# Sums of decay logs as two one-pass products on split logs, in a hybrid mixer and mixture-of-experts layer

## The chip, the cores and the metric

The kernel runs on one core of a Trainium2 chip. The metric is the device time of one execution in microseconds (us). Five engines share the work: TensorE (PE, with its weight loads PEld), VectorE (DVE), ScalarE (ACT), GpSimd (POOL) and SyncE (SP), which issues the transfers.

## The reference, cut to what matters

One layer over 512 latent tokens and 256 context tokens: a normalisation, one input projection, four token mixers side by side, gates and an output projection, then a top-2 mixture of 32 experts. The change lies in the second mixer, a state-space scan in chunks of 128 positions, for 8 heads in 2 groups and 2 directions. Within a chunk it needs, for every pair of positions, the exponential of the sum of the decay logs `dt * a` between them:

```python
a_cs = jnp.cumsum((dt * a).reshape(b, nc, SSM_CHUNK, h), axis=2)
...
seg = a_cs[:, :, :, None, :] - a_cs[:, :, None, :, :]
lmat = jnp.exp(jnp.where(tri, seg, -jnp.inf))
scores = jnp.einsum("bcihn,bcjhn->bcijh", cc, bc) * lmat
y_diag = jnp.einsum("bcijh,bcjhp->bcihp", scores, xd)
```

## The kernel before

All steps of the program up to the experts stand in one list, which `timeline()` (line 67) writes out. Each engine walks the same list in order and does its own part of each step, so the order on every engine is fixed by hand; engines meet through semaphores. Results of TensorE go to eight banks, and `bank_plan()` (line 185) says which step uses which bank; a step that reuses a bank waits until the last reader has read it.

The scan has, for each chunk c (0 to 3) and group g (0, 1), five steps: `G` (the products of B and C), `seg` with direction d = 0, `seg` with d = 1, `yoff` and `y`. I write seg(c,g,d) for one of the 16 seg steps. `side()` in the timeline strews these steps between the large products of the gates and branch projections (`gate` and `proj`, lines 951 to 975) and the steps of the attention heads (`S`: scores of two heads, `T`: transposes of one, `O`: values of two). Attention is used up when chunk 1 ends, so chunks 2 and 3 lie between gates and projections alone.

A seg step goes through four engines:

- POOL (line 1985) writes `Am[:, d]`, a 128x512 block: the triangle of ones in the constants `CT`, times the decay log of each of the four heads in a group (`dta`). It may overwrite the block as soon as the product of the group before has read it.
- TensorE (line 883) multiplies a strict triangle of `CT` with that block, in float32: the sums of the logs, 128x512.
- ACT (line 1270) takes the exponential into `E[:, d]`; reading frees the bank.
- DVE (line 1674) multiplies `E` with the masked `G` product (`Gm`, lines 1665 to 1668), and the step `y` uses it.

In chunks 0 and 1 the steps G, seg, seg, yoff and y all use bank 7; in chunks 2 and 3 a seg with d = 1 uses bank 5 and G and y bank 3. The weights of the gates and projections are split into a high and a low part of type float32r: `split_hi` on ACT (line 1119, tile `ring_hi`) and `split_lo` on DVE (line 1403, tile `ring_lo`); a product is then three passes. In the trace every ACT instruction has line 1107, most products have line 671, and most two-operand DVE instructions have line 1386, since helpers issue them.

The places of the list that the prediction speaks of, from line 101 on:

```python
("S", 7), ("G", 0, 0), ("proj", 3, 5), ("T", 13), ("seg", 0, 0, 0), ("gate", 3, 6)
("S", 10), ("seg", 0, 1, 0), ("proj", 2, 0), ("T", 19), ("seg", 0, 1, 1), ("gate", 2, 1)
("S", 15), ("seg", 1, 1, 0), ("proj", 2, 5), ("T", 29), ("seg", 1, 1, 1), ("gate", 2, 6)
("proj", 2, 7), ("seg", 2, 0, 0), ("seg", 2, 0, 1), ("gate", 0, 0)
("seg", 2, 1, 0), ("proj", 0, 1), ("seg", 2, 1, 1), ("gate", 0, 2)
("proj", 0, 4), ("seg", 3, 1, 0), ("seg", 3, 1, 1), ("gate", 0, 5)
```

Of the kernel before, what the change touches and what calls it, by code (L numbers as in the profile page):

```python
# [287 lines left out]
def build(nc, xT, ctxT, adaw, stream, consts, cossin, dft, cols, rows, wv, wrt, umap, wa, wb, w2, h2d, ybuf, gfin, out):  # L288
# [3 lines left out]
    def at(name, off, shape, dt=F32):  # L292
        return nc.alloc_sbuf_tensor_at(name, shape, dt, offset=BASE + off)
# [21 lines left out]
    fodd = at("fodd", 57344, [P, 2, 256])  # L315
    V = at("V", 65536, [P, 2, NCH * 256])
    E = at("E", 65536, [P, 2, S])
    Am = at("Am", 65536 + 4096, [P, 2, S])
    pads = at("pads", 73728, [P, 2, 772])
    acc = at("acc", 73728 + 6176, [P, 2, 772])  # L320
    th = at("th", 73728 + 12352, [P, 2, 772])
# [21 lines left out]
    zs = at("zs", 149696, [P, NCH, S])  # L343
    xs = at("xs", 157888, [P, 6, S])
    btm = at("btm", 157888 + 12288, [P, 6, P])
    cs = at("cs", 173248, [P, 2, S])
    xd = at("xd", 173248, [P, 2, S])
    H = at("H", 177344, [P, KD, S])
# [89 lines left out]
    def bk(b, n=1):  # L438

        return psum[:, b:b + n, :].rearrange("p b n -> p (b n)")  # L440
# [21 lines left out]
    dt_abs, dt_exp, dta_ready, ea_ready, wdd_ready, cds_ready = map(sem, "dt_abs dt_exp dta_ready ea_ready wdd_ready cds_ready".split())  # L462
    z_tanh, fodd_ready = sem("z_tanh"), sem("fodd_ready")
    smax_ready, exp_done, prob_ready = sem("smax_ready"), sem("exp_done"), sem("prob_ready")
    xdd_ready, am_ready, xd_ready = map(sem, "xdd_ready am_ready xd_ready".split())
    m_ready, gm_ready, y_done, ysq_done, ystd, ynorm_done = map(sem, "m_ready gm_ready y_done ysq_done ystd ynorm_done".split())
    bhi_ready, blo_ready = sem("bhi_ready"), sem("blo_ready")
    gate_done, merge_done = sem("gate_done"), sem("merge_done")
# [69 lines left out]
    def job_full(eng, s):  # L538
        b, n = plan[s]
        eng.wait_ge(full[b], n)  # L540

    def job_read(eng, s):

        b, n = plan[s]
        eng.wait_ge(empty[b], n)
# [123 lines left out]
    def _(pe):  # L669
        def mm(out, lhsT, rhs, start, stop):  # L670
            return nc.tensor.matmul(out, lhsT, rhs, start=start, stop=stop)  # L671
# [75 lines left out]
        for s in steps:  # L747
# [130 lines left out]
            elif k0 == "seg":  # L878
                c, g, d = s[1:]
                b = claim(pe, s)  # L880
                pe.wait_ge(am_ready, 2 * (2 * c + g) + d + 1)
                m = C_GT if d == 0 else C_LT
                mm(bk(b), CT[:, m:m + P], Am[:, d, :], True, True).then_inc(full[b], 1)
            elif k0 == "yoff":
                c, g = s[1:]
                b = claim(pe, s)
# [217 lines left out]
    def _(act):  # L1104
        t = Tally(act)
        def A(out, in_, f, **kw):
            return nc.scalar.activation(out, in_, f, **kw)  # L1107
# [8 lines left out]
        for k in range(NCC * 2):  # L1116
            A(sq[:, KD + k, :], hcx[:, 2 * k:2 * k + 2, :].rearrange("p a n -> p (a n)"), ACT.Square).then_inc(*t(sq_ready))

        def split_hi(i):

            x = split_tiles[i]
            arrived(act, x)
            if hi_before[x]:
                released(act, hi_before[x])
            A(hi_place(x), place(x), ACT.Copy).then_inc(*t(hi_ready))
            t.settle()

        for s in steps:
# [133 lines left out]
            elif k0 == "seg":  # L1262
                c, g, d = s[1:]
                b, _n = plan[s]
                job_full(act, s)
                if 2 * c + g == 0:
                    job_full(act, ("F", 3))
                else:
                    job_full(act, ("y", (2 * c + g - 1) // 2, (2 * c + g - 1) % 2))
                A(E[:, d, :], bk(b), ACT.Exp).then_inc(*t(empty[b], plan[s][1]))  # L1270
            elif k0 == "ynorm":
                act.wait_ge(y_done, 8)
                for c in range(NCH):
# [102 lines left out]
    def _(v):  # L1376
# [94 lines left out]
        for s in steps:  # L1471
# [173 lines left out]
            elif k0 == "st":  # L1645
# [10 lines left out]
                else:  # L1656
# [3 lines left out]
                            hb(cds[:, c, d, :], HD), ALU.mult))  # L1660
                    TT(dst, ytmp[:, 0, :], bk(b)[:, 0:256], ALU.add).then_inc(*t(empty[b], plan[s][1]))
            elif k0 == "G":
                job_full(v, s)
                if s[1:] == (0, 0):
                    link(TT(Gm[:, 0, :], bk(b)[:, 0:P], CT[:, C_LE:C_LE + P], ALU.mult))
# [288 lines left out]
    def _(g_):  # L1954
# [7 lines left out]
        for s in steps:  # L1962
            k0 = s[0]
            t.settle()
            if k0 == "st":
                d, k = s[1:]
                c = st_chunk[d][k]
                if s == ("st", 0, 0):
                    g_.wait_ge(wdd_ready, 1)
                    job_read(g_, ("z", 3))  # L1970
                else:
                    job_full(g_, st_prev[s])
                job_read(g_, ("xtr", c))
                G_.tensor_tensor(xdd[:, :].rearrange("p (h n) -> p h n", h=8),  # L1974
                                 xs[:, c, :].rearrange("p (h n) -> p h n", h=8),
                                 hb(wdd[:, c, d * 8:d * 8 + 8], HD), ALU.mult).then_inc(*t(xdd_ready))
            elif k0 == "seg":
                c, g, d = s[1:]
                if (c, g) == (0, 0):
                    job_full(g_, ("F", 3))  # L1980
                    g_.wait_ge(rope_ready, 5)
                else:
                    job_full(g_, ("seg", (2 * c + g - 1) // 2, (2 * c + g - 1) % 2, d))
                m = C_LE if d == 0 else C_GE
                G_.tensor_tensor(Am[:, d, :].rearrange("p (h n) -> p h n", h=4),
                                 CT[:, m:m + P].unsqueeze(1).to_broadcast([P, 4, P]),
                                 hb(dta[:, c, d * 8 + g * 4:d * 8 + g * 4 + 4], P), ALU.mult).then_inc(*t(am_ready))
                if g == 0:
                    if c:
                        job_full(g_, ("y", c - 1, 1))  # L1990
                    G_.tensor_tensor(xd[:, d, :].rearrange("p (h n) -> p h n", h=8),
                                     xs[:, c, :].rearrange("p (h n) -> p h n", h=8),
                                     hb(dtv[:, c, d * 8:d * 8 + 8], HD), ALU.mult).then_inc(*t(xd_ready))
# [199 lines left out]
```

## Time and profile before

| | us |
|---|---|
| median of 3 runs | 1240.94 (1236.69 to 1243.14) |
| the profiled execution | 1238.36 |
| its span | 1236.5 |
| TensorE busy | 1120.7 |
| VectorE busy | 562.1 |
| ScalarE busy | 312.0 |
| GpSimd busy | 125.7 |
| mean granted TensorE clock | 0.969 |

The span is the time from the first to the last instruction of the profiled execution; 1.86 us of its device time lie around it. The first seg step starts at 397 us of the span, the last ends at 605 us. Busy time of an engine is a sum over instructions; what a wait costs is read from the stretch in which it lies.

### The profile page before, as it was taken

The numbers are of one execution on the slowest core, as the hardware profiler recorded it, in microseconds if no ns is written. First come the engines' busy times: TensorE is split into PE (matmuls) and PEld (weight loads), VectorE is DVE, ScalarE is ACT, GpSimd is POOL, SyncE is SP. The second block draws the span as 40 slices with busy tenths as digits, with TensorE's granted clock in tenths as the row PEclk, the third lists the DMA queues.
The fourth block names the chain that finished last, engine by engine and source line by source line (L and its number), as shares of the span: only waits on it lengthen the run. The fifth ranks groups of instructions, "written<-read, shape, count | busy, mean of one in ns | idle before, by whom it ended". The sixth has DMA issues, their size and how long they took to land.

```text
span 1236.5 us, 15883 instructions
## 1 busy us (share of the span) xinstructions
PE 1120.7 (91%) x5636; PEld 706.2 (57%) x5636; DVE 562.1 (45%) x986; ACT 312.0 (25%) x518; POOL 125.7 (10%) x178
## 2 busy tenths in 40 slices
PE   3699999988999999999999998999999999977782
PEld 0598878876666677777778787533333333322221
DVE  2768567643676677765554445512111111211115
ACT  2643222232433443332253333100000000000003
POOL 0000000000112001012000100022222211211110
PEclk8699999989999999999999998899999999999996
DMA  9223635440021111121222375899999999999965
GB/s 389 115 103 136 238 136 197 177 153 1 27 77 52 48 55 52 52 68 52 81 74 102 111 324 203 342 406 390 420 428 422 419 425 405 426 427 426 424 264 210
DMA packets 39572, 273.85 MB, mean 221 GB/s; under 512 B 7274, under 2 KB 7786, under 8 KB 27616
## 3 DMA queue, kind: packets, MB, share of 16 engines
q1 hardware_dynamic: 33920, 264.89, 53.4%
q0 software_dynamic: 5600, 8.26, 1.8%
q8 instruction: 33, 0.54, 0.2%
q14 instruction: 19, 0.16, 0.0%
HBM read 269.86 MB, written 13.37 MB: 229 GB/s over the span
## 4 chain that ended last, share of the span: by engine, by line
PE 73%; DMA 11%; DVE 9%; ACT 3%; issue 2%; SPq 1%; DVEq 0%; ACTq 0%; POOL 0%; POOLq 0%
PE psum L671 69%; DMA ering<-in_wb 8%; DMA hcx<-in_ctxT 2%; DVE amx L1632 2%; DVE sc L1621 1%; PE psum L687 1%; PE psum L937 1%; DVE ring_lo L1386 1%; DMA xr<-token_rows,idx 1%; PE psum L709 1%; DVE ytmp L1386 1%; ACT ring_hi L1107 1%; DVE amx L1633 0%; ACT E L1107 0%; ACT Hx L1107 0%
## 5 line engine op out<-in xcount | busy, mean ns | idle before, releaser
L671 PE MATMUL psum<-ering,xs 128*64 128x512 f32 x1056 | 237.3, 600 | 27.9 <-DMA ering<-in_wb 14.8
L671 PE MATMUL psum<-Hhi,ring_hi 128*128 128x512 f32 x472 | 191.5, 406 | 2.0 <-DVE ring_lo L1386 2.0
L671 PE MATMUL psum<-Hlo,ring_hi 128*128 128x512 f32 x472 | 185.2, 392 | 0.0
L671 PE MATMUL psum<-Hhi,ring_lo 128*128 128x512 f32 x472 | 183.9, 390 | 0.0
L671 PEld LDWEIGHTS psum<-ering,xs 128*64 128x64 f32 x1056 | 72.7, 137 | 169.6 <-issue 132.4
L1386 DVE TENSOR_TENSOR ring_lo<-ring,ring_hi 128x1024 fp32r<-128x1024 f32 x83 | 102.8, 1239 | 107.5 <-ACT ring_hi L1107 106.1
L1386 DVE TENSOR_TENSOR sg<-sg,psum 128x256 f32<-128x256 f32 x66 | 27.8, 421 | 260.6 <-ACT sg L1107 259.4
L671 PE MATMUL psum<-ering,at 128*64 128x512 f32 x528 | 119.4, 597 | 0.7 <-DVE ysb L1386 0.7
L1107 ACT ACTIVATE ring_hi<-ring 128x1024 fp32r<-128x1024 f32 x83 | 88.0, 1060 | 63.3 <-PE psum L671 52.4
L671 PEld LDWEIGHTS psum<-Hhi,ring_hi 128*128 128x128 f32 x472 | 88.7, 188 | 26.4 <-issue 8.0
L671 PEld LDWEIGHTS psum<-Hlo,ring_hi 128*128 128x128 f32 x472 | 88.7, 188 | 20.1 <-issue 2.6
L671 PEld LDWEIGHTS psum<-Hhi,ring_lo 128*128 128x128 f32 x472 | 88.6, 188 | 19.9
L1107 ACT ACTIVATE sg<-psum 128x256 f32<-128x256 f32 x33 | 12.7, 383 | 245.0 <-PE psum L671 245.0
L671 PEld LDWEIGHTS psum<-ering,at 128*64 128x64 f32 x528 | 35.5, 137 | 65.2 <-issue 65.2
L1386 DVE TENSOR_TENSOR ysb<-psum,G 128x512 f32<-128x512 f32 x33 | 22.8, 691 | 81.4 <-PE psum L671 77.1
L1107 ACT ACTIVATE gth<-psum,half 128x512 f32<-128x512 f32 x32 | 22.0, 688 | 126.4 <-PE psum L671 121.5
L1107 ACT ACTIVATE at<-psum 128x256 f32<-128x256 f32 x33 | 12.7, 383 | 140.8 <-PE psum L709 140.8
L1974 POOL TENSOR_TENSOR xdd<-xs,wdd 128x512 f32<-128x512 f32 x10 | 10.4, 1042 | 368.0 <-DVE zs L1604 272.5
L671 PE MATMUL psum<-bhi,ring_hi 128*128 128x512 f32 x96 | 40.9, 426 | 0.0
L1107 ACT ACTIVATE sc<-sc,amx 128x512 f32<-128x512 f32 (+1 forms) x32 | 24.8, 776 | 57.0 <-DVE amx L1633 57.0
L671 PE MATMUL psum<-blo,ring_hi 128*128 128x512 f32 x96 | 38.0, 396 | 0.0
L671 PE MATMUL psum<-bhi,ring_lo 128*128 128x512 f32 x96 | 38.0, 395 | 0.0
(325 smaller groups left out, 1507.9 us busy)
## 6 DMA issues: line engine op xcount, KB each, us to landing
ering<-in_w SPq DMA_DIRECT2D x28, 2048.0 KB, 16.3
ering<-in_wb SPq DMA_DIRECT2D x28, 2048.0 KB, 19.8
ering<-in_wa SPq DMA_DIRECT2D x28, 2048.0 KB, 15.6
ring<-in_stream SPq DMA_DIRECT2D x87, 512.0 KB, 4.1
ada_ring<-in_stream SPq DMA_DIRECT2D x32, 512.0 KB, 3.3
ada<-in_adaw SPq DMA_DIRECT2D x4, 2048.0 KB, 17.6
gat<-expert_rows SPq DMA_DIRECT2D x4, 1024.0 KB, 8.1
Hx<-in_xT SPq DMA_DIRECT2D x1, 2048.0 KB, 16.7
```

What stands on the lines that cost most here:

```text
L671: return nc.tensor.matmul(out, lhsT, rhs, start=start, stop=stop)
L687: ins = nc.tensor.transpose(XT[h][:, q * P:q * P + P], xr[h][:, q * P:q * P + P], ID)
L709: ins = nc.tensor.transpose(AT[h][:, q * P:q * P + P], sg[h][:, q * P:q * P + P], ID)
L937: ins = nc.tensor.transpose(bk(b, 2)[:, i * P:i * P + P], sc[:, h % 3, i * P:i * P + P], ID)
L1107: return nc.scalar.activation(out, in_, f, **kw)
L1386: return V_.tensor_tensor(out, a, b, op)
L1621: ins = V_.scalar_tensor_tensor(sc[:, h % 3, 0:S], bk(3 + g), HD ** -0.5, CT[:, C_MASK + mo:C_MASK + mo + S], ALU.mult, ALU.add)
L1632: link(V_.tensor_reduce(amx[:, h, 0:1], sc[:, h % 3, 0:W], AX.X, ALU.max))
L1974: G_.tensor_tensor(xdd[:, :].rearrange("p (h n) -> p h n", h=8), xs[:, c, :].rearrange("p (h n) -> p h n", h=8), hb(wdd[:, c, d * 8:d * 8 ...
```

## The change

The decay logs of the four latent chunks (128x64 numbers) are split into a high part of type float32r and the rest, both in a new tile `dhl`; DVE does this in two instructions at step G(0,0), after the last two state steps. POOL makes `Am` from the high part, as a float32r block. A second block, `Alo` (two buffers, one for each direction), is made from the low part by ACT: four activations of 128x128 for each seg step, each the triangle of `CT` scaled by a column of `dhl`. The triangles that TensorE multiplies with are copied once into a float32r tile `mFR`, by ACT, too. TensorE's float32 product becomes two float32r products that add up in the same bank, and it now waits for `Alo` as well as for `Am`. ACT makes the first low block at step seg(0,0,0), and each further one right after the exponential of the seg step before.

```diff
@@ PE, seg
                 pe.wait_ge(am_ready, 2 * (2 * c + g) + d + 1)
-                m = C_GT if d == 0 else C_LT
-                mm(bk(b), CT[:, m:m + P], Am[:, d, :], True, True).then_inc(full[b], 1)
+                pe.wait_ge(alo_ready, 2 * (2 * c + g) + d + 1)
+                mm(bk(b), mFR[:, d, :], Am[:, d, :], True, False)
+                mm(bk(b), mFR[:, d, :], Alo[d][:, :], False, True).then_inc(full[b], 1)
@@ ACT
+        def seg_low(c, g, d):
+
+            if (c, g) > (0, 0):
+                job_full(act, ("seg", (2 * c + g - 1) // 2, (2 * c + g - 1) % 2, d))
+            m = C_LE if d == 0 else C_GE
+            for h in range(4):
+                o = c * 16 + d * 8 + g * 4 + h
+                ins = A(Alo[d][:, h * P:h * P + P], CT[:, m:m + P], ACT.Copy, scale=dhl[:, 1, o:o + 1].bitcast(F32))
+                ins.then_inc(*t(alo_ready if h == 3 else act_c))
...
             elif k0 == "seg":
                 c, g, d = s[1:]
                 b, _n = plan[s]
+                if (c, g, d) == (0, 0, 0):
+                    job_full(act, st_steps[-1])
+                    act.wait_ge(dhl_ready, 2)
+                    for d_ in range(2):
+                        m = C_GT if d_ == 0 else C_LT
+                        A(mFR[:, d_, :], CT[:, m:m + P], ACT.Copy).then_inc(*t(mfr_ready))
+                    seg_low(0, 0, 0)
                 job_full(act, s)
...
                 A(E[:, d, :], bk(b), ACT.Exp).then_inc(*t(empty[b], plan[s][1]))
+                if 2 * c + g < 7 or d == 0:
+                    seg_low(*((c, g, 1) if d == 0 else (c + g, 1 - g, 0)))
@@ DVE, G
+                if s[1:] == (0, 0):
+
+                    for q in range(2):
+                        job_full(v, st_steps[q - 2])
+                        job_read(v, st_steps[q - 2])
+                    flat_ = dta[:, 0:NCH, :].rearrange("p c n -> p (c n)")
+                    V_.tensor_copy(dhl[:, 0, :], flat_).then_inc(*t(dhl_ready))
+                    v.wait_ge(dhl_ready, 1)
+                    TT(dhl[:, 1, :], flat_, dhl[:, 0, :].bitcast(F32), ALU.subtract).then_inc(*t(dhl_ready))
@@ POOL, seg
+                if (c, g, d) == (0, 0, 0):
+                    g_.wait_ge(dhl_ready, 1)
                 G_.tensor_tensor(Am[:, d, :].rearrange("p (h n) -> p h n", h=4),
                                  CT[:, m:m + P].unsqueeze(1).to_broadcast([P, 4, P]),
-                                 hb(dta[:, c, d * 8 + g * 4:d * 8 + g * 4 + 4], P), ALU.mult).then_inc(*t(am_ready))
+                                 hb(dhl[:, 0, o:o + 4].bitcast(F32), P), ALU.mult).then_inc(*t(am_ready))
```

How the order moves at three places follows. A row is an instruction with its output, its inputs, its shape and the semaphores it waits for.

ACT around its step seg(0,0,0), before; `PT1` is the attention's copy of step T(13), `E` the exponential of the first seg:

```order
L1107 ACTIVATE amx_82<-RW_109,amx_82 128x1
L1107 ACTIVATE PT1_128<-psum 128x640 [waits bank_full2,bank_full5,exp_done]
L1107 ACTIVATE E_73<-psum 128x512 [waits bank_full7,bank_read5]
L1107 ACTIVATE ring_hi_51<-ring_49 128x1024 [waits bank_full0,tile_in3,bank_read7]
L1107 ACTIVATE gth_79<-psum,half_116 128x512 [waits bank_read1,bank_full0,hi_ready]
```

and with the change:

```order
L1112 ACTIVATE amx_82<-RW_113,amx_82 128x1
L1112 ACTIVATE PT1_132<-psum 128x640 [waits bank_full2,bank_full5,exp_done]
L1112 ACTIVATE mFR_107<-CT_111 128x128 [waits dhl_ready,bank_full7,bank_read5]
L1112 ACTIVATE mFR_107<-CT_111 128x128
L1112 ACTIVATE Alo0_104<-CT_111,dhl_106 128x128 x4
L1112 ACTIVATE E_73<-psum 128x512 [waits bank_full7]
L1112 ACTIVATE Alo1_105<-CT_111,dhl_106 128x128 x4
L1112 ACTIVATE ring_hi_51<-ring_49 128x1024 [waits bank_full0,tile_in3,alo_ready]
L1112 ACTIVATE gth_79<-psum,half_120 128x512 [waits bank_read1,bank_full0,hi_ready]
```

Six copies stand between the attention's copy and the first exponential, and four more behind it.

TensorE at seg(2,0,0) and seg(2,0,1), between a projection (`bhi`, `blo2`) and a gate (`Hhi`, `Hlo`), before:

```order
L671 MATMUL psum<-bhi_97,ring_lo_50 128x512
L671 MATMUL psum<-Am_74,CT_107 128x512 [waits am_ready,bank_read7]
L671 MATMUL psum<-Am_74,CT_107 128x512 [waits am_ready,bank_read5]
L671 MATMUL psum<-Hhi_52,ring_hi_51 128x512 [waits bank_read0,lo_ready,hi_ready]
L671 MATMUL psum<-Hlo_53,ring_hi_51 128x512
```

and with the change:

```order
L675 MATMUL psum<-bhi_97,ring_lo_50 128x512
L675 MATMUL psum<-Am_74,mFR_107 128x512 [waits alo_ready,am_ready,bank_read7]
L675 MATMUL psum<-Alo0_104,mFR_107 128x512
L675 MATMUL psum<-Am_74,mFR_107 128x512 [waits alo_ready,am_ready,bank_read5]
L675 MATMUL psum<-Alo1_105,mFR_107 128x512
L675 MATMUL psum<-Hhi_52,ring_hi_51 128x512 [waits bank_read0,lo_ready,hi_ready]
```

Two products become four, and each pair waits for its low block; nothing stands between the two pairs.

ACT at the same two steps, before:

```order
L1107 ACTIVATE ring_hi_51<-ring_49 128x1024 [waits bank_full0,tile_in1,bank_read0]
L1107 ACTIVATE E_73<-psum 128x512 [waits bank_full7,hi_ready]
L1107 ACTIVATE E_73<-psum 128x512 [waits bank_full7,bank_full5,bank_read7]
L1107 ACTIVATE ring_hi_51<-ring_49 128x1024 [waits bank_full1,tile_in2,bank_read5]
L1107 ACTIVATE bhi_97<-attT_88 128x512 [waits bank_full1,bank_read2,hi_ready]
```

and with the change:

```order
L1112 ACTIVATE ring_hi_51<-ring_49 128x1024 [waits bank_full0,tile_in1,bank_read0]
L1112 ACTIVATE E_73<-psum 128x512 [waits bank_full7,hi_ready]
L1112 ACTIVATE Alo1_105<-CT_111,dhl_106 128x128 [waits bank_full7]
L1112 ACTIVATE Alo1_105<-CT_111,dhl_106 128x128 x3
L1112 ACTIVATE E_73<-psum 128x512 [waits bank_full7,bank_full5,alo_ready]
L1112 ACTIVATE Alo0_104<-CT_111,dhl_106 128x128 [waits bank_full7]
L1112 ACTIVATE Alo0_104<-CT_111,dhl_106 128x128 x3
L1112 ACTIVATE ring_hi_51<-ring_49 128x1024 [waits bank_full1,tile_in2,alo_ready]
```

The block `Alo1` that TensorE's second pair waits for is made behind the exponential of the first pair.

## Rows read from the trace of the kernel before

**Rows 1.** The page: busy time, share of the span, instructions of each engine

```profile
PE 1120.7 (91%) x5636; PEld 706.2 (57%) x5636; DVE 562.1 (45%) x986; ACT 312.0 (25%) x518; POOL 125.7 (10%) x178
```

**Rows 2.** Groups by form: count, busy us, mean ns of one, idle before

```profile
L671 PE MATMUL psum<-Am,CT 128*128 128x512 f32 x32 | 17.0, 621 | 3.9 <-ACT E L1107 3.2 <-DVE Gm L1386 0.7
L1107 ACT ACTIVATE w<-lg 128x128 f32<-128x128 f32 x1 | 0.3, 310 | 0.7 <-DVE lg L1764 0.7
L1386 DVE TENSOR_TENSOR wdd<-dtv,dec 128x96 f32<-128x96 f32 x1 | 0.3, 260 | 3.4 <-ACT dec L1107 3.4
```

**Rows 3.** Timeline of PE in a gate: start us, us, instruction, idle before

```profile
618.06 0.39 PE L671 MATMUL psum<-Hlo,ring_hi 128*128 128x512 f32 x1
618.29 0.39 PE L671 MATMUL psum<-Hhi,ring_lo 128*128 128x512 f32 x1
```

**Rows 4.** Timeline of PE and ACT at seg(2,0,0) and seg(2,0,1)

```profile
544.02 1.88 PE L671 MATMUL psum<-Am,CT 128*128 128x512 f32 x4
545.13 0.60 ACT L1107 ACTIVATE E<-psum 128x512 f32<-128x512 f32 x1 [3.51 <-PE psum L671]
545.99 0.60 ACT L1107 ACTIVATE E<-psum 128x512 f32<-128x512 f32 x1 [0.26 <-PE psum L671]
```

**Rows 5.** Timeline of four engines around seg(0,0,0)

```profile
378.91 1.04 POOL L1985 TENSOR_TENSOR Am<-CT,dta 128x512 f32<-128x512 f32 x1
...
396.22 0.71 PE L937 MATMUL psum<-CT,sc 128*128 128x128 f32 x5
397.32 1.13 PE L671 MATMUL psum<-Am,CT 128*128 128x512 f32 x2 [0.39 <-DVE Gm L1386]
...
396.65 0.61 DVE L1386 TENSOR_TENSOR Gm<-psum,CT 128x128 f32<-128x128 f32 x2
...
397.85 0.70 ACT L1107 ACTIVATE PT<-psum 128x640 f32<-128x640 f32 x1
```

**Rows 6.** Timeline of ACT: eight copies scaled by a column, in a row

```profile
787.62 2.27 ACT L1107 ACTIVATE oneb<-oneb,QC 128x102 f32<-128x102 f32 x8 [18.12 <-DVE oneb L1386]
```

**Rows 7.** Timeline of PE and ACT at seg(0,1,1) and seg(1,1,1)

```profile
444.83 1.12 PE L671 MATMUL psum<-Am,CT 128*128 128x512 f32 x2 [1.52 <-ACT E L1107]
...
444.18 0.60 ACT L1107 ACTIVATE E<-psum 128x512 f32<-128x512 f32 x1
...
519.74 1.13 PE L671 MATMUL psum<-Am,CT 128*128 128x512 f32 x2 [1.68 <-ACT E L1107]
...
519.09 0.60 ACT L1107 ACTIVATE E<-psum 128x512 f32<-128x512 f32 x1
```

**Rows 8.** Timeline of PE at yoff(0,0) and yoff(1,0)

```profile
413.22 1.13 PE L671 MATMUL psum<-prevS,xbcT 64*128 64x256 f32 x4 [0.89 <-ACT E L1107]
...
490.00 1.13 PE L671 MATMUL psum<-prevS,xbcT 64*128 64x256 f32 x4 [1.46 <-ACT E L1107]
```

**Rows 9.** Timeline of ACT at seg(2,1,0) and of PE at seg(2,1,1)

```profile
566.94 0.60 ACT L1107 ACTIVATE E<-psum 128x512 f32<-128x512 f32 x1
...
568.55 1.02 PE L671 MATMUL psum<-Am,CT 128*128 128x512 f32 x2
```

**Rows 10.** Two waits of PE; stretches: us, busy of PE, PEld, DVE, ACT, POOL, PEclk, DMA share, GB/s

```profile
304.55 0.63 PE L937 MATMUL psum<-CT,sc 128*128 128x128 f32 x4 [2.48 <-DVE sc L1425]
...
305.00:306.00 1.00, 1.00 (x12) 0.89 (x12) 0.32 (x1) 0.60 (x1) 0.00 (x0) 0.68 0.00 0
306.00:307.00 1.00, 1.00 (x11) 0.78 (x9) 0.00 (x0) 0.00 (x0) 0.00 (x0) 0.50 0.06 16
307.00:308.00 1.00, 1.00 (x3) 0.81 (x4) 0.86 (x2) 0.00 (x0) 0.00 (x0) 0.50 0.00 0
308.00:309.00 1.00, 1.00 (x4) 0.81 (x3) 0.93 (x3) 0.14 (x1) 0.00 (x0) 0.61 0.00 0
...
626.93 0.47 PE L671 MATMUL psum<-Hhi,ring_hi 128*128 128x512 f32 x1 [2.01 <-DVE ring_lo L1386]
...
627.00:628.00 1.00, 1.00 (x5) 0.83 (x6) 0.13 (x1) 0.77 (x1) 0.00 (x0) 1.00 0.00 0
```

More of the change, by code:

```diff
@@ L317, in build @@
     E = at("E", 65536, [P, 2, S])
-    Am = at("Am", 65536 + 4096, [P, 2, S])
+    Am = at("Am", 65536 + 4096, [P, 2, S], FR)
     pads = at("pads", 73728, [P, 2, 772])
@@ L345, in build @@
     btm = at("btm", 157888 + 12288, [P, 6, P])
+    Alo = [at("Alo0", 157888 + 12288, [P, S], FR), at("Alo1", 92288 + 8192, [P, S], FR)]
+    dhl = at("dhl", 157888 + 12288 + 2048, [P, 2, NCH * 16], FR)
+    mFR = at("mFR", 103552, [P, 2, P], FR)
     cs = at("cs", 173248, [P, 2, S])
@@ L464, in build @@
     smax_ready, exp_done, prob_ready = sem("smax_ready"), sem("exp_done"), sem("prob_ready")
-    xdd_ready, am_ready, xd_ready = map(sem, "xdd_ready am_ready xd_ready".split())
+    xdd_ready, am_ready, xd_ready, alo_ready, dhl_ready, mfr_ready = map(
+        sem, "xdd_ready am_ready xd_ready alo_ready dhl_ready mfr_ready".split())
     m_ready, gm_ready, y_done, ysq_done, ystd, ynorm_done = map(sem, "m_ready gm_ready y_done ysq_done ystd ynorm_done".split())
@@ L1983, in _ @@
                     job_full(g_, ("seg", (2 * c + g - 1) // 2, (2 * c + g - 1) % 2, d))
-                m = C_LE if d == 0 else C_GE
+                m, o = C_LE if d == 0 else C_GE, c * 16 + d * 8 + g * 4
+                if (c, g, d) == (0, 0, 0):
+                    g_.wait_ge(dhl_ready, 1)
                 G_.tensor_tensor(Am[:, d, :].rearrange("p (h n) -> p h n", h=4),
                                  CT[:, m:m + P].unsqueeze(1).to_broadcast([P, 4, P]),
-                                 hb(dta[:, c, d * 8 + g * 4:d * 8 + g * 4 + 4], P), ALU.mult).then_inc(*t(am_ready))
+                                 hb(dhl[:, 0, o:o + 4].bitcast(F32), P), ALU.mult).then_inc(*t(am_ready))
                 if g == 0:
```

## The prediction, made blind

> **What bounds the kernel now.** I read the page first, then the groups by form, then the timelines around each seg step, then the granted clock. The page shows TensorE busy for 91% of the span and ACT for 25% [rows 1], so a pass saved on TensorE is worth something and ACT has room on average. The average does not say where the room lies. All engines walk one list, so what counts at each of the 16 seg steps is whether TensorE comes there before or after what it waits for. The 16 products are 32 records of one group, with 3.9 us of idle time before them in all, 3.2 us of it put down to ACT's exponential [rows 2]: seg steps already meet ACT late at places.
>
> **What one product gives.** Two float32 products in a row start at 544.02, and their exponentials start 0.86 us apart (545.13, 545.99) [rows 4]: a float32 product holds TensorE for 0.86 us. One float32r pass of the same shape starts 0.23 us after the one before [rows 3]. Two of them are 0.46, so a seg step saves 0.40 us and 16 save 6.4. Four of these are worth nothing: seg(0,0,1), seg(0,1,0), seg(1,0,1) and seg(1,1,0) lie between an S step and a wait that ends only when DVE and ACT have worked through that S step's two heads: yoff(0,0) and yoff(1,0) [rows 8], seg(0,1,1) and seg(1,1,1) [rows 7]. Twelve remain: −4.8 us at most.
>
> **What a low block costs ACT.** No row shows this copy at 128 columns. Eight copies of 102 columns, scaled by a column, take 2.27 us at 0.367 each in the rest of the trace, so they start some 0.27 apart [rows 6]; an unscaled-by-column activation of 128x128 takes 0.31 [rows 2]. I take 0.30 from start to start and 0.38 for the last: 1.28 us for four. The bounds are 1.09 (four at 0.27) and 1.5 (four at 0.38, no overlap). That is 20 us more on ACT over a stretch of 208 us, and most low blocks are made several us before they are asked for. Five are not.
>
> **The first seg, seg(0,0,0).** POOL now makes `Am` after DVE's split and no longer at 378.91 [rows 5]. DVE's two new instructions on 64 columns cost about 0.25 each (0.26 for 96 columns [rows 2]), so `Gm` ends near 397.8 in place of 397.26, and POOL's block, 1.04 us, near 398.2. For POOL writing float32r there is no row; it may cost nothing or a few tenths, and stays under what follows. ACT is later: its attention copy ends at 398.55 [rows 5], then come two copies of the triangle (2 x 0.31) and four low ones (1.28), and with the 0.05 us that lie between ACT's end and TensorE's start elsewhere, TensorE starts at 400.5 in place of 397.32: +3.18, less the 0.40 saved: **+2.78**. TensorE has nothing else to do meanwhile, since its queue is in order; the gate behind it, and the attention scores that DVE works on next, all start that much later, so nothing gives it back.
>
> **seg(0,1,1) and seg(1,1,1).** TensorE waits for the exponential that starts at 444.18 and 519.09 and begins 0.65 us after it [rows 7]. Now it needs the low block that ACT makes behind that exponential: 0.60 + 1.28 + 0.05 = 1.93 after it starts. +1.28, less 0.40: +0.88 each, **+1.76**.
>
> **The two pairs without a step between, seg(2,0,·) and seg(3,1,·).** Before, a pair takes 1.72 us. Now the first takes 0.46, its exponential starts 0.25 after it (545.13 is 1.11 after 544.02, of which 0.86 is the product [rows 4]), takes 0.60, the copies 1.28 and the start 0.05: the second product begins at 2.64 and ends at 3.10. +1.38 each, **+2.76**. The attention's `bhi` copies behind the first pair get two low blocks, some 2.6 us, later on ACT, but the gate in front of their use has 24 passes, 5.5 us at 0.23, and is itself 1.4 late; I cost this at nothing. If that cover were short, 1.2 us would show.
>
> **The rest.** At seg(2,1,1) a projection stands between; the exponential starts at 566.94 after a weight split, the block is there at 568.87, and TensorE, without the 0.40, comes at 568.15 [rows 9]: it waits 0.72 and saves 0.80, **−0.08**. seg(1,0,0), seg(3,0,0) and seg(3,0,1) have a gate or an S step in front of them: **−1.20**. The sum is 2.78 + 1.76 + 2.76 − 0.08 − 1.20 = **+6.0 us**.
>
> **The clock.** After TensorE had waited 2.48 us before 304.55, the granted clock fell to 0.5, the lower of its two levels (1.2 in place of 2.4 GHz); the missing shares of the four rows, 0.32 + 0.50 + 0.50 + 0.39, make 1.7 us of work lost [rows 10]. After a wait of 2.01 us before 626.93 it stayed at 1.00 [rows 10]. The new waits are some 3.6 us at seg(0,0,0) (0.39 + 3.18), 2.8 at seg(0,1,1) (1.52 + 1.28), 3.0 at seg(1,1,1) (1.68 + 1.28), and about 2.2 at each pair. The first three are longer than the one that cost the clock, the pairs lie between the two rows and nearer the harmless one. The rows do not show that every such wait is punished, so I count two of the three: 2 x 1.7 = **+3.4**. The Trainium skill (TensorE: Matmul & The Clock Gate, section "Why this matters for your kernels") says not to leave idle gaps between bursts of products because an idle TensorE is put back to the lower clock. By that rule all three long waits cost it, and the total would be 6.0 + 5.1 = 11.1; without any fall it is 6.0. [...]
>
> **The sum** is +9.4 us. Against the profiled execution (span 1236.5, time 1238.36) that is 1247.8. The profiled execution lies 2.6 below the median of the runs, 1240.94; the four times shown average 1239.8, and I set the forecast from there: **1249.2 us**.
>
> **Rivals.** (1) The clock holds everywhere: +6.0, 1245.8. For it: the wait of 2.01 us, and the 1.52 and 1.68 of today at two of the three places [rows 7], are not far below. Against: the 2.48 us row. (2) The clock falls more often: at all three long waits, 6.0 + 3 x 1.7 = +11.1, 1250.9, or at the two pairs as well, 6.0 + 5 x 1.7 = +14.5, 1254.3. For three: each is longer than the wait that cost it [rows 10]. Against five: the 2.01 us row. [...] (3) The other side: ACT's copies run in time that ACT has, and only the saved passes count. For it: ACT is busy 25% and eleven of the sixteen blocks are made well ahead. With twelve savings that is −4.8, 1235.0; with all sixteen −6.4, 1233.4. The five waits add 3.18 + 2 x 1.28 + 2 x 2.18 + 0.72 = 10.8; the sign turns where they come to less than 4.8, that is, less than half of what I read. Even with copies that cost 0.5 us for four in place of 1.28, the waits for the exponential itself stay. (4) The change doesn't do what it says: a float32r pass from `mFR` runs no faster than a float32 record. Then the 4.8 are missing: +14.2, 1254.0. Against: the passes of the gates, 0.23 apart [rows 3].
>
> **Chances.** My forecast (the waits, with one or two falls of the clock) 0.34, rival 1 0.30, rival 2 0.18, rival 3 0.14, rival 4 0.04. A measurement of this kernel tells some 0.5%, 6.2 us, from no change. Forecast: 0.8 slower, 0.2 same. Rival 1 lies on the border: 0.45 slower, 0.55 same. Rivals 2 and 4: slower. Rival 3: 0.25 faster, 0.7 same, 0.05 slower. Sum: slower 0.63, same 0.33, faster 0.04. My forecast's own range is 1246 to 1251 (one or two falls, copies at 1.09 to 1.5). The range reaches down to 1240, which takes in rival 1 with the spread of the runs, and up to 1256 for rivals 2 and 4; rival 3 is left out.
>
> **What would show it.** In the trace of the changed kernel: two records in each seg group of 0.23 from start to start; `Alo` in fours, some 0.3 apart; idle time before the seg products that ends with ACT's `Alo`, about 3.6, 2.8, 3.0, 2.2, 2.2 and 0.7 us at the six steps; the granted clock at 0.5 in the microseconds after the long ones. I am wrong if `Alo` ends no wait over 1 us, if four copies take much more or less than 1.28, or if the stretch from 380 to 620 us does not get longer.

## The result and the profile after

The changed kernel takes **1252.3 us** (median of 6 runs, 1249.93 to 1256.82) against 1239.65 (6 runs, 1236.69 to 1243.14) of the kernel before: ratio **1.0107, 95% interval 1.0087 to 1.0127**. It is slower, by 12.7 us; the forecast was 1249.2, that is 9.4 slower. The measured time lies just above the forecast's own range (1246 to 1251) and inside the stated one (1240 to 1256). The profiled execution has a span of 1249.8 us.

The page's line of busy times of the changed kernel:

```profile
PE 1121.9 (90%) x5636; PEld 709.8 (57%) x5636; DVE 562.8 (45%) x988; ACT 331.2 (26%) x584; POOL 124.8 (10%) x178
```

Its groups by form (line, engine, operation, output and inputs, count, then busy us, mean ns of one, idle time before them and what ended it):

```profile
L1112 ACT ACTIVATE Alo<-CT,dhl 128x128 fp32r<-128x128 f32 x64 | 20.3, 390 | 0.0
...
L2020 POOL TENSOR_TENSOR Am<-CT,dhl 128x512 fp32r<-128x512 f32 x16 | 17.0, 1064 | 139.5 <-PE psum L675 121.3 <-DVE dhl L1693 17.7 <-POOL xd L2026 0.2
...
L675 PE MATMUL psum<-Am,mFR 128*128 128x512 f32 x16 | 7.7, 480 | 14.9 <-ACT Alo L1112 14.6 <-DVE Gm L1410 0.3
...
L675 PE MATMUL psum<-Alo,mFR 128*128 128x512 f32 x16 | 6.7, 422 | 0.0
```

Against [rows 1], ACT has 66 activations and 19.2 us more, TensorE as many instructions as before. Against [rows 2], the idle time ahead of the seg products went from 3.9 to 14.9 us, and 14.6 of it now ends with `Alo`, the low block. POOL's `Am`, now written as float32r, has a median of 1.04 us, as before [rows 5]; the mean of 1064 ns holds a few longer ones.

The timeline of TensorE in the changed kernel shows where these waits are (start, duration, instruction, idle before it and what ended that):

```profile
398.06 0.47 PE L675 MATMUL psum<-Am,mFR 128*128 128x512 f32 x1 [3.47 <-ACT Alo L1112]
...
415.15 1.13 PE L675 MATMUL psum<-prevS,xbcT 64*128 64x256 f32 x4 [1.29 <-ACT E L1112]
...
449.62 0.47 PE L675 MATMUL psum<-Am,mFR 128*128 128x512 f32 x1 [3.17 <-ACT Alo L1112]
...
495.73 1.13 PE L675 MATMUL psum<-prevS,xbcT 64*128 64x256 f32 x4 [1.87 <-ACT E L1112]
...
526.88 0.76 PE L675 MATMUL psum<-Am,mFR 128*128 128x512 f32 x1 [3.46 <-ACT Alo L1112]
...
556.06 0.47 PE L675 MATMUL psum<-Am,mFR 128*128 128x512 f32 x1 [1.99 <-ACT Alo L1112]
...
581.28 0.47 PE L675 MATMUL psum<-Am,mFR 128*128 128x512 f32 x1 [0.54 <-ACT Alo L1112]
...
617.57 0.47 PE L675 MATMUL psum<-Am,mFR 128*128 128x512 f32 x1 [1.99 <-ACT Alo L1112]
```

The six that end with `Alo` are seg(0,0,0), seg(0,1,1), seg(1,1,1), seg(2,0,1), seg(2,1,1) and seg(3,1,1), the steps of the prediction. The two that end with E, at 415.15 and 495.73, are yoff(0,0) and yoff(1,0), where TensorE arrives 0.40 earlier than in [rows 8] and waits that much longer: the saved passes ahead of them turned into idle time. The timeline of ACT shows what TensorE waits for, at the first seg step and at the pair seg(2,0,·):

```profile
396.24 0.51 ACT L1112 ACTIVATE mFR<-CT 128x128 fp32r<-128x128 f32 x2
396.65 1.26 ACT L1112 ACTIVATE Alo<-CT,dhl 128x128 fp32r<-128x128 f32 x4
398.80 0.60 ACT L1112 ACTIVATE E<-psum 128x512 f32<-128x512 f32 x1 [0.88 <-PE psum L675]
...
554.16 0.60 ACT L1112 ACTIVATE E<-psum 128x512 f32<-128x512 f32 x1 [3.12 <-PE psum L675]
554.65 1.26 ACT L1112 ACTIVATE Alo<-CT,dhl 128x128 fp32r<-128x128 f32 x4
```

Four copies take 1.26 us, and they begin 0.49 us after the exponential does, so they overlap its end by 0.1.

Then the granted clock. In the kernel before no microsecond from 390 to 640 us was below 1.00. In the changed kernel there are six stretches with a fall, that is, with the clock at 0.5 for some time (columns as in [rows 10]; PEclk is the third number from the right):

```profile
399.00:403.00 4.00, 4.00 (x12) 3.11 (x12) 3.70 (x5) 2.62 (x6) 1.42 (x2) 0.57 0.00 0
416.00:420.00 4.00, 4.00 (x12) 2.98 (x11) 3.71 (x10) 2.03 (x3) 0.00 (x0) 0.57 0.02 4
450.00:455.00 5.00, 5.00 (x17) 3.92 (x16) 4.05 (x9) 3.03 (x7) 0.00 (x0) 0.66 0.00 0
525.00:533.00 8.00, 6.12 (x15) 4.85 (x16) 5.61 (x11) 5.15 (x12) 0.00 (x0) 0.57 0.25 100
556.00:560.00 4.00, 3.94 (x10) 3.12 (x11) 1.58 (x3) 3.01 (x7) 1.04 (x1) 0.57 0.43 173
617.00:622.00 5.00, 4.43 (x13) 3.52 (x14) 1.04 (x2) 1.02 (x3) 0.00 (x0) 0.66 0.00 0
```

Five of them lost 1.7 us each (4 x 0.43, 5 x 0.34), the one at 525 twice that (8 x 0.43 = 3.4): 11.9 us, 11.4 where TensorE was busy. They lie at the end of five of the six waits for a low block, or right behind it, and behind yoff(0,0). The sixth wait, the 0.54 us at seg(2,1,1), has none.

**One measure for all runs.** I take the stretch from the read of gate(3,4) by ACT to its read of gate(1,0). It holds all seg steps, and its length is free of what happens ahead of it or in the experts. Per kernel this is one row of the view by stretches (times, length, then TensorE's busy time; PEclk is again the third number from the right). Of the kernel before, and of the changed one:

```profile
373.79:643.64 269.85, 257.72 (x1448) 195.23 (x1447) 175.25 (x317) 101.25 (x170) 28.90 (x25) 1.00 0.17 59
```

```profile
372.22:657.97 285.75, 262.71 (x1448) 202.59 (x1447) 175.90 (x319) 120.36 (x235) 28.05 (x25) 0.96 0.16 56
```

The stretch grew by 15.9 us. With the clock's 11.4 (the missing share of the clock in each microsecond, times TensorE's busy share in it) taken off, 4.5 remain for everything else. The same row splits these 4.5. TensorE's idle time, the length less the busy time, went from 12.13 to 23.04 us: +10.9. Its busy time, less the clock's 11.4, went from 257.72 to 251.3: −6.4, which is sixteen times 0.40. The span grew less than the stretch, by 13.3. Of the other 2.6 us, 1.57 were a lead that the changed kernel has when the stretch begins and, within 0.01, at TensorE's first product of `CT` with `xbcT` (266.75 in place of 268.33 us), ahead of anything that the change touches.

### The profile page after: what moved, and what is told of

Same layout as the page of the kernel before. It is cut to its first block and busy times, and to the rows that moved or that the text cites. A ratio compares the mean times of both kernels' runs of the same rounds, so it can differ in the third digit from the quotient of the medians.

```text
span 1249.8 us, 15954 instructions
## 1 busy us (share of the span) xinstructions
PE 1121.9 (90%) x5636; PEld 709.8 (57%) x5636; DVE 562.8 (45%) x988; ACT 331.2 (26%) x584; POOL 124.8 (10%) x178
## 5 line engine op out<-in xcount | busy, mean ns | idle before, releaser
L675 PE MATMUL psum<-Hlo,ring_hi 128*128 128x512 f32 x472 | 189.3, 401 | 0.0
L675 PE MATMUL psum<-Hhi,ring_lo 128*128 128x512 f32 x472 | 187.7, 398 | 0.0
L675 PEld LDWEIGHTS psum<-Hhi,ring_hi 128*128 128x128 f32 x472 | 91.1, 193 | 25.8 <-issue 6.0
L675 PEld LDWEIGHTS psum<-Hhi,ring_lo 128*128 128x128 f32 x472 | 91.2, 193 | 20.9
L675 PEld LDWEIGHTS psum<-Hlo,ring_hi 128*128 128x128 f32 x472 | 91.2, 193 | 19.8 <-issue 1.0
L1112 ACT ACTIVATE sg<-psum 128x256 f32<-128x256 f32 x33 | 12.7, 383 | 244.7 <-PE psum L675 244.7
L1112 ACT ACTIVATE at<-psum 128x256 f32<-128x256 f32 x33 | 12.7, 383 | 141.1 <-PE psum L713 141.1
```

## Experiments

Every experiment starts from the changed kernel, but for the last. The table has the medians, the ratio to the kernel before that ran on the same chip, the length of the stretch, what the clock lost in it while TensorE was busy, and the rest, against the 269.85 us of before. The median and the ratio are of all runs, the other columns of the one profiled execution. The kernel before had medians of 1238.84 us beside the first four experiments and 1241.70 beside the last four, so a range in us is to be read with the ratio beside it.

| kernel | median us | ratio (95%) | stretch | clock | rest | rest − before |
|---|---|---|---|---|---|---|
| before | 1239.65 | | 269.85 | 0 | 269.85 | |
| changed | 1252.30 | 1.0107 (1.0087–1.0127) | 285.75 | 11.4 | 274.4 | +4.5 |
| waits filled | 1246.93 | 1.0052 (1.0031–1.0073) | 276.70 | 1.7 | 275.0 | +5.1 |
| blocks a group ahead | 1240.74 | 1.0007 (0.9985–1.0029) | 274.23 | 6.7 | 267.5 | −2.3 |
| first block early | 1245.85 | 1.0045 (1.0029–1.0060) | 279.10 | 7.8 | 271.3 | +1.4 |
| both moves | 1236.18 | 0.9974 (0.9959–0.9990) | 269.36 | 5.1 | 264.3 | −5.6 |
| copies, old product | 1241.52 | 0.9998 (0.9980–1.0015) | 273.52 | 3.4 | 270.1 | +0.3 |
| product, no copies | 1240.19 | 0.9982 (0.9962–1.0002) | 267.72 | 1.7 | 266.0 | −3.8 |
| both moves, filled | 1232.01 | 0.9917 (0.9893–0.9941) | 264.51 | 0.0 | 264.5 | −5.3 |
| before, filled early | 1239.89 | 0.9994 (0.9975–1.0012) | 271.49 | 1.7 | 269.8 | −0.1 |

### The waits filled with passes

```python
passes = {('seg', 0, 0, 0): 14, ('yoff', 0, 0): 5, ('seg', 0, 1, 1): 13, ('yoff', 1, 0): 7,
          ('seg', 1, 1, 1): 14, ('seg', 2, 0, 1): 8, ('seg', 2, 1, 1): 2, ('seg', 3, 1, 1): 8}
def keep_busy(s, n):
    user = next(x for x in steps[steps.index(s):] if x in plan and plan[x][0] == 0)
    claim(pe, user)
    for _ in range(n):
        mm(bk(0), Hhi[:, 0, 0:P], Hhi[:, 0, :], True, True)
...
    if s in passes:
        keep_busy(s, passes[s])
```

> The changed kernel with extra float32r passes on TensorE, 2 to 14 of 0.23 us, just ahead of eight places where it waits (seg(0,0,0), yoff(0,0), seg(0,1,1), yoff(1,0), seg(1,1,1), seg(2,0,1), seg(2,1,1), seg(3,1,1)). They read a weight block that is long there and write a bank that the next gate overwrites, so nothing uses their results and no engine but TensorE has more to do. Theory (waits plus clock): the waits of about 5 us stay in time, only filled, and the granted clock holds at 1.00 between 390 and 640 us; the 11.9 us lost there to the clock come back, and the kernel takes 1239 to 1242 us, within 2 us of the kernel before. Rival (the low clock only goes with waits that would cost as much anyway, or ACT's 64 copies delay everything): at least 8 of the 12 us stay, 1248 us or more, although the clock reads 1.00.

Measured: 1246.93 us, between the two ranges. Its stretch, and TensorE's longest waits in it (engine, tile and line, what it waited for: us, times, longest):

```profile
377.33:654.03 276.70, 269.91 (x1519) 208.88 (x1518) 175.97 (x319) 120.40 (x236) 28.06 (x25) 0.99 0.17 58
```

```profile
PE psum L675 <- DVE ytmp L1421: 1.9, 2, 1.7
PE psum L675 <- DVE ring_lo L1421: 1.7, 1, 1.7
PE psum L675 <- ACT Alo L1123: 0.9, 4, 0.3
```

TensorE did 71 useless passes more and the stretch became 9.1 us shorter, because the clock held in all of it but one place, a wait of 1.66 us that was not filled. So the clock's loss is real time and not a companion of the waits. The rest stayed at +5.1, that is, filling does not touch the waits' own price. By all runs 6.8 us came back (the ratio went from 1.0107 to 1.0052), with some 2.5 us of uncertainty in each ratio, so the 9.1 of the one trace is within reach and not confirmed to the microsecond. The number in the expectation is missed on the high side by 5 us, because it took 11.9 us off the median of the changed kernel. Worked up from the kernel before, the waits' own 5.1 and the one fall of 1.7 make +6.8, and the ratio says +6.4 (3.8 to 9.0). The two ways differ by some 3 us since the medians of the two kernels lie 12.7 apart where the stretches of the profiled executions lie 15.9 apart.

### Low blocks a group ahead

```diff
-                if 2 * c + g < 7 or d == 0:
-                    seg_low(*((c, g, 1) if d == 0 else (c + g, 1 - g, 0)))
+                if (c, g, d) == (0, 0, 0):
+                    seg_low(0, 0, 1)
+                if 2 * c + g < 7:
+                    seg_low(c + g, 1 - g, d)
```

> The changed kernel with each low block but the first two made one group earlier: behind the exponential of seg(c,g,d) ACT makes the block of the next group in the same direction. ACT does the same 64 copies. Theory (waits plus clock): the waits for the low block at seg(0,1,1), seg(1,1,1), seg(2,0,1), seg(2,1,1) and seg(3,1,1) fall back to those of the kernel before (1.5, 1.7, none, none, none), so about 2 x 1.28 + 2 x 2.18 + 0.7 = 7.6 us of waiting and the four falls of the clock there, some 8.5 us, come back less what the exponential of the second direction is late: 1236 to 1240 us; the wait of 3.5 us at seg(0,0,0) and its fall stay. Rival (ACT's load, wherever the copies stand): 1248 us or more, with idle time moved to other waits for ACT.

Measured: 1240.74 us. The stretch, and TensorE's longest waits in it:

```profile
377.07:651.30 274.23, 257.69 (x1448) 199.79 (x1447) 176.44 (x319) 120.35 (x235) 28.38 (x25) 0.98 0.17 58
```

```profile
PE psum L675 <- ACT E L1112: 7.3, 4, 2.2
PE psum L675 <- ACT Alo L1112: 3.5, 1, 3.5
PE psum L675 <- DVE ytmp L1412: 2.4, 2, 2.2
```

Of six waits for a low block the first is left, and the rest of the stretch fell by 6.9 us (7.6 expected) with the same 64 copies: their place cost the time, not their number. The waits for the exponential E did not return to those of before. They are longer by what the saved pass no longer covers: 1.92 and 2.21 in place of 1.52 and 1.68 [rows 7]. Behind both the clock fell, and behind yoff(1,0) (1.88 us) too, three falls more than the one that was expected. The profiled execution is the slowest of the twelve, which go from 1234.93 to 1245.98, with a mean granted clock of 0.969 in the fastest and 0.957 in the slowest. How many falls the median has, just above what was expected, no trace tells.

### The first block early

```diff
@@ ACT, seg
-                if (c, g, d) == (0, 0, 0):
...
-                    seg_low(0, 0, 0)
@@ ACT, gate
+                if (n, d) == (3, 5):
+                    job_full(act, st_steps[-1])
+                    act.wait_ge(dhl_ready, 2)
...
+                    seg_low(0, 0, 0)
...
@@ DVE: the split of the logs stands behind the last st step, no longer in G(0,0)
```

> The changed kernel with only the split of the decay logs, the two copies of the triangle and the first low block made earlier: DVE splits behind the last step of the state table, ACT copies at the gate before seg(0,0,0). Theory: the wait of 3.5 us before seg(0,0,0) goes or falls under 0.5 us, and with it the fall of the clock behind it (1.7 us), less up to 0.8 us that DVE loses again beside POOL: 3.5 to 5 us faster than the changed kernel, about 1248; the other five waits for the low block stay as they are. Rival (only saved passes and ACT's load count): within 1.5 us of the changed kernel.

Measured: 1245.85 us, 6.5 less than the changed kernel; 5 were expected at most. The stretch, and TensorE's longest waits in it:

```profile
372.41:651.51 279.10, 259.41 (x1448) 200.25 (x1447) 174.78 (x319) 120.38 (x236) 28.79 (x25) 0.97 0.16 57
```

```profile
PE psum L675 <- ACT Alo L1112: 11.0, 5, 3.3
PE psum L675 <- ACT E L1112: 3.2, 2, 1.9
```

Five waits for a low block, 11.0 us, where there were six with 14.6. The rest fell by 3.1 us, close to the 3.18 by which the prediction had TensorE start later here. Two falls of the clock went, that behind the first seg and that behind yoff(0,0), although the wait at yoff(0,0) stayed as it was, 1.29. This second one is what goes beyond the expectation.

### Both moves

> Both moves at once: every low block made a group ahead, and the split, the triangle copies and the first low block made earlier. Theory: no wait over 0.5 us ends with a low block, the clock falls in the seg stretch at most where the kernel before waited too, and twelve saved passes of 0.40 us are what remains: 1233 to 1237 us, 3 to 6 us faster than the kernel before. Rival (ACT's 64 copies cost time wherever they stand): 1243 us or more.

Measured: 1236.18 us, ratio 0.9974, within the expected 1233 to 1237 and the first version that beats the kernel before. No wait ends with `Alo`. The rest is 5.6 us under that of before; the twelve saved passes (4.8) and the 0.8 us told of at the end add up to that. The stretch, and the longest waits left, by TensorE's timeline:

```profile
372.55:641.91 269.36, 256.18 (x1448) 198.61 (x1447) 175.25 (x319) 120.43 (x235) 29.11 (x25) 0.98 0.17 59
```

```profile
442.46 0.50 PE L675 MATMUL psum<-Am,mFR 128*128 128x512 f32 x1 [1.92 <-ACT E L1112]
...
518.18 0.51 PE L675 MATMUL psum<-Am,mFR 128*128 128x512 f32 x1 [2.07 <-ACT E L1112]
...
558.23 0.49 PE L675 MATMUL psum<-xbcT 64*128 64x128 f32 x2 [2.18 <-DVE ytmp L1413]
```

Behind each of these three the clock fell once, 5.1 us in all, nearly what the passes gain. The kernel before waited at the same places for 1.52, 1.68 and 1.67 us and kept its clock.

### Copies with the old product, and the product without copies

```diff
@@ copies with the old product
-                pe.wait_ge(alo_ready, 2 * (2 * c + g) + d + 1)
-                mm(bk(b), mFR[:, d, :], Am[:, d, :], True, False)
-                mm(bk(b), mFR[:, d, :], Alo[d][:, :], False, True).then_inc(full[b], 1)
+                m = C_GT if d == 0 else C_LT
+                mm(bk(b), CT[:, m:m + P], Am[:, d, :].bitcast(F32), True, True).then_inc(full[b], 1)
@@ product without copies (seg_low is not called; mFR is scaled by 0.5)
-                pe.wait_ge(alo_ready, 2 * (2 * c + g) + d + 1)
+                pe.wait_ge(mfr_ready, 2)
                 mm(bk(b), mFR[:, d, :], Am[:, d, :], True, False)
-                mm(bk(b), mFR[:, d, :], Alo[d][:, :], False, True).then_inc(full[b], 1)
+                mm(bk(b), mFR[:, d, :], Am[:, d, :], False, True).then_inc(full[b], 1)
```

> The changed kernel with the seg product back to one float32 product, of the constants' triangle with the high part of the logs alone; ACT still makes the triangle copies and all 64 low copies, which nothing reads, so TensorE never waits for them. The low part of the logs is left out of the sums. Theory (TensorE's waits for the low block and the clock after them): 1238 to 1242 us, near the kernel before; the first seg step waits about 1 us for POOL's late block, and no fall of the clock follows. Rival (20 us more of copies on ACT delay the exponentials, gates and splits): 1246 us or more, with new waits of TensorE for ACT's E or gth in their place.

Measured: 1241.52 us, the rest +0.3 us. The stretch, and TensorE's wait at the first seg:

```profile
374.48:648.00 273.52, 260.88 (x1448) 197.42 (x1447) 176.38 (x319) 120.30 (x235) 28.48 (x25) 0.99 0.17 58
```

```profile
398.42 1.10 PE L675 MATMUL psum<-Am,CT 128*128 128x512 f32 x2 [1.57 <-POOL Am L2019]
```

ACT is busy for 120.3 us here as in the changed kernel (120.36) and 101.25 in the one before, and it costs nothing that can be told: the wait at the first seg is 1.2 us longer (1.57, for POOL's late block, in place of 0.39 [rows 5]), and less the 0.8 us told of at the end that makes 0.4, where the rest is +0.3. That falsifies ACT's load as a cause. One thing had not been expected: the clock fell twice, behind waits of 1.82 and 1.77 us.

> The changed kernel without the low copies on ACT: both float32r passes take the high part's block, with a triangle of one half, so the low part of the logs is left out of the sums. Theory: what is left is the gain of the product, twelve times 0.40 = 4.8 us, less about 1 us at the first seg step, which still waits for the split, the triangle and POOL's block, and less up to 3.4 us if the clock falls at seg(0,1,1) and seg(1,1,1), where TensorE now waits 0.4 us longer than in the kernel before (1.9 and 2.1): 1235 to 1240 us, no later than the kernel before. Rival (the two passes themselves, or POOL writing float32r, cost the time): 1246 us or more.

Measured: 1240.19 us, just above the expected 1235 to 1240, with ratio 0.9982 (0.9962 to 1.0002), which alone doesn't tell a gain. The stretch, the group of the products, and the first of them in TensorE's timeline:

```profile
372.63:640.35 267.72, 252.87 (x1448) 196.53 (x1447) 176.35 (x319) 101.78 (x171) 28.38 (x25) 0.99 0.17 60
```

```profile
L675 PE MATMUL psum<-Am,mFR 128*128 128x512 f32 x32 | 10.6, 424 | 6.7 <-ACT E L1112 4.1 <-ACT mFR L1112 2.3 <-DVE Gm L1407 0.3
```

```profile
397.31 0.70 PE L675 MATMUL psum<-Am,mFR 128*128 128x512 f32 x2 [2.30 <-ACT mFR L1112]
```

With the clock's 1.7 taken off, the stretch is 3.8 us under that of before, with 2.3 us still waited at the first seg. So the product is a gain, and the change lost it by where the low blocks stand. One of the waits of about 2 us cost the clock, at seg(1,1,1).

### The best version, and a control

> Both moves (low blocks a group ahead, the first one early) and float32r passes of 0.23 us, whose results are overwritten, in seven remaining waits of TensorE: the two ahead of the state table's transposes and the first attention transposes (3.25 and 2.48 us), yoff(0,0), seg(0,1,1), yoff(1,0), seg(1,1,1) and G(2,1). Theory: no wait ends later than in the version with both moves, and the 8.4 us that the clock took there between 240 and 640 us (3.3 and 5.1) come back: 1227 to 1231 us. Rival (the clock's losses are hidden behind other engines): within 2 us of that version, 1234 to 1238.

```python
passes = {('xtr', 0): 13, ('T', 0): 10, ('yoff', 0, 0): 5, ('seg', 0, 1, 1): 7, ('yoff', 1, 0): 7,
          ('seg', 1, 1, 1): 8, ('G', 2, 1): 8}
```

Measured: **1232.01 us** (1229.55 to 1232.24), ratio **0.9917 (0.9893 to 0.9941)**, 7 to 13 us faster than the kernel before and slightly above the expected 1227 to 1231. The stretch, and what TensorE waits for longest in it:

```profile
369.73:634.24 264.51, 259.43 (x1483) 201.38 (x1482) 175.26 (x319) 120.43 (x235) 29.11 (x25) 1.00 0.17 60
```

```profile
PE psum L675 <- DVE ring_lo L1424: 1.7, 1, 1.7
PE psum L675 <- ACT E L1123: 0.8, 3, 0.3
```

The clock is 1.00 throughout, and the rest is that of both moves within 0.3 us. The span is 7.2 us under that version's, but not all of it is owed to the passes: 4.9 us come from the stretch, and 1.7 are a lead that was there at TensorE's first product of `CT` with `xbcT` (265.98 in place of 267.66 us), where nothing differs yet. The other 0.6 is a gain of 1.6 behind the filled wait of 2.48 us, less 0.5 lost behind the filled wait of 3.25 us and 0.5 behind the stretch.

> The kernel before, with the same kind of passes in its two long waits alone (13 before the third transposition of the state inputs, 10 before the first attention transposes). Nothing of the change is in it. Theory: the two falls of the clock behind these waits (4.4 us lost while TensorE was busy) go: 1233 to 1236 us. Rival (hidden losses): 1238 to 1241, as before.

Measured: 1239.89 us, ratio 0.9994: a miss, and by its number the rival's. The trace tells why the number is not the rival's proof. The fall behind the wait of 2.48 us is gone, the other shrank and came later:

```profile
275.00:281.00 6.00, 5.03 (x19) 3.55 (x19) 0.17 (x1) 1.22 (x3) 0.00 (x0) 0.72 0.00 0
304.00:310.00 6.00, 6.00 (x42) 5.18 (x41) 3.49 (x7) 2.73 (x8) 0.00 (x0) 1.00 0.00 0
```

TensorE behind the first place, in the kernel before and then in this one, where the last row is of the second place (in the kernel before it is the row at 304.55 in [rows 10]):

```profile
279.71 1.97 PE L671 MATMUL psum<-CT,uT 128*128 128x256 f32 x8
...
289.78 0.72 PE L671 MATMUL psum<-kT,qT 64*128 64x128 f32 x8 [1.48 <-DVE uT L1611]
```

```profile
277.11 3.57 PE L671 MATMUL psum<-CT,uT 128*128 128x256 f32 x8
...
288.78 0.71 PE L671 MATMUL psum<-kT,qT 64*128 64x128 f32 x8 [1.49 <-DVE uT L1622]
...
303.54 0.63 PE L948 MATMUL psum<-CT,sc 128*128 128x128 f32 x4 [0.17 <-DVE sc L1436]
```

This kernel was 1.1 us ahead already at the first product of `CT` with `xbcT` (267.22 in place of 268.33), where nothing differs. It is 2.6 ahead at the products of `uT`, so filling the first wait gave 1.5; then the clock fell on these products, and the lead is back to 1.0 at the first attention score and at 303.54. When ACT reads the first gate, at 314.96 in place of 317.58, the lead is 2.6 again: filling the second wait gave 1.6, as the theory has it. Of this lead 1.6 was lost at yoff(1,0), where the clock fell behind a wait of 1.47 us that had kept it before. Whether filling these two waits alone pays is left open; a median over 12 runs does not tell 2 us here. It does say that the gain of the best version is not owed to these two fillings alone.

## Why the prediction was right in its sign and near in its time, and which term was mis-sized

- **Where TensorE waits.** Six waits were forecast, with 3.6, 2.8, 3.0, 2.2, 0.7 and 2.2 us; measured 3.47, 3.17, 3.46, 1.99, 0.54 and 1.99: 14.6 in sum against 14.5. The second and the third are longer by the saved pass, which the prediction booked apart.
- **What a block costs.** 1.26 us for four copies (1.28 forecast). In the product without copies, and where the blocks are made a group ahead, these waits are not there.
- **What a product gives.** 0.40 us, as forecast: TensorE's busy time in the stretch, less the clock's loss, is 6.4 us lower than before in the changed kernel, and between 6.1 and 6.8 lower in the other versions with two passes and no fillings. Rival 3, that the copies hide, is wrong for the order of the copies that the change has; with both moves the kernel took 1236.18, near its 1235.0.
- **The sum of waits and savings, +6.0**, came out at +4.5. Of the 1.5 us between them 0.8 is a gain that I had not looked for: in the kernel before POOL wrote `Am` and `xd` while DVE worked on the state table, and now it writes them later. The other 0.7 is in the rows: the waits at the two pairs and at seg(2,1,1) are 0.2 shorter each than forecast, and the wait of 2.01 us [rows 10] is 1.74. No run tried it.
- **The clock, +3.4**, is the term that was mis-sized: 11.4 us were lost where TensorE was busy. The step that failed is the reading of [rows 10]: from one wait of 2.01 us that kept its clock I took the pairs to be harmless, and looked at the new long waits alone. The clock fell behind all three of these, as rival 2 has it, one of them twice as long; and behind both pairs and a yoff of 1.29 us as well. The rule that the prediction quotes from the Trainium skill (TensorE: Matmul & The Clock Gate, section "Why this matters for your kernels") is given there for gaps above a length that the prediction left out; the three long waits here are above it, and the pairs' 1.99 us, the 1.29 at yoff(0,0) and the 2.48 of [rows 10] are below. So by it three falls come, as in the first form of rival 2. The trace agrees with it at the three long waits, and shows falls behind these shorter ones, too.
- **Why the time still came near.** In part this is luck. The waits were 1.5 too dear and the clock 8.0 too cheap; the lead of 1.6 us ahead of the stretch, which the change did not make, and 1.0 behind it leave 13.3 between the two profiled executions. The medians lie 12.7 apart, against 9.4 forecast. 1252.3 lies between rival 2's three falls (1250.9) and its five (1254.3): the mechanism of that rival, not of the forecast, is what ran.

## What to carry to other kernels

A pass saved on the busiest engine pays only if the work that was moved off it is ready in time: 64 copies on an engine that was busy for 25% cost nothing that could be told when no product had to wait for them, and 11 us more of waiting when six blocks came too late. Where TensorE gains a wait of about 2 us, price the clock with it: a fall cost 1.7 us here, nearly as much as the wait itself, and came behind 12 of 21 such waits. Compare such kernels stretch by stretch, waits apart from clock, since falls come and go by a few per execution and blur the medians.

## What the runs showed of the hardware that I had not expected

**The fall of the clock is not a matter of the wait's length alone.** Over all ten kernels, in the one trace of each from 262 to 650 us: every wait of 2.48 us or more had a fall to 0.5 at its end or behind it (22 of 22, of which 16 are two early waits that eight kernels share), of those from 1.82 to 2.30 us 12 of 21, of those from 1.28 to 1.77 us 4 of 39. The wait of 1.9 us at yoff(1,0) fell in the version with blocks ahead and held in four others; the longest that held is the 2.30 above. And the two kernels whose wait near 272 us was filled show a fall at 276.3 and 277.3 us with no wait over 0.64 us in the 15 us ahead of it. What decides is open.

**The same wait, other falls.** Behind the wait of 3.26 us near 272 us, where the kernels are alike, the clock was low for 3 to 17 us in different kernels' executions (273 to 277 with both moves, 271 to 288 with the waits of the seg steps filled). It costs time: from the first product of `CT` with `xbcT` to the first attention score, TensorE takes 25.8 us with the waits filled and 25.7 with the blocks ahead, the two with the clock low for 17 us, and 20.9 to 21.6 in the other eight kernels. These 4 us are a good part of the 3 to 11 us by which runs of one kernel differ, if other runs have such falls, too; only one of each is traced.

**POOL slows one DVE instruction.** One of the last products on the state table, in DVE's timeline of the kernel before, beside POOL's `Am` and `xd`, and then of the changed kernel with POOL idle:

```profile
381.14 1.21 DVE L1386 TENSOR_TENSOR ytmp<-prevS,cds 128x256 f32<-128x256 f32 x1
```

```profile
379.57 0.42 DVE L1410 TENSOR_TENSOR ytmp<-prevS,cds 128x256 f32<-128x256 f32 x1
```

The same instruction takes 1.21 and 0.42 us. The 0.8 us was on TensorE's path, which waited 1.04 us for `prevS` before and 0.25 after. In all ten traces it takes 1.21 in the two where POOL works beside it and 0.42 in the other eight. Not every DVE instruction is slowed: the scaling of the scores out of a bank takes 0.69 us at 378.99, beside POOL, as it does in the changed kernel without.
